# Neighbourhood attention: turning and scaling the probabilities in one product with a diagonal matrix

## The diff under test

VectorE no longer scales the probabilities. It scales the rows of the identity by the reciprocal sums, which makes a diagonal 128x128 matrix for each head of the round, in two buffers in a part of the arena that is free by then. TensorE multiplies each 128x128 piece of the unscaled probabilities, as weights, with that matrix, so that the result is turned and scaled. The diagonal matrix's buffer makes VectorE wait for the turns of two rounds before.

```diff
-    PR2, PT2 = 10240, 12288
+    PR2, PT2, SCALES = 10240, 12288, 27648
...
             step(dve.reciprocal(small[:, o + 6:o + 8], small[:, o + 4:o + 6]))
             settle()
+            if n >= 2:
+                dve.wait_ge(transposed, before + 2 * (n - 2) + 2)
             for i in range(2):
-                p = A(PR2 + (n % 2) * 1024 + i * 512, 512)
-                dve.tensor_scalar(p, p, small[:, o + 6 + i:o + 7 + i], None, MUL).then_inc(probs_ready, 1)
+                dve.tensor_scalar(A(SCALES + (2 * (n % 2) + i) * P, P), ident[:, :], small[:, o + 6 + i:o + 7 + i], None,
+                                  MUL).then_inc(probs_ready, 1)
...
                 for kt in range(4):
-                    last = pe.transpose(banks[2 + i][:, kt * P:(kt + 1) * P],
-                                        A(PR2 + (n % 2) * 1024 + i * 512 + kt * P, P), ident[:, :])
+                    last = pe.matmul(banks[2 + i][:, kt * P:(kt + 1) * P],
+                                     A(PR2 + (n % 2) * 1024 + i * 512 + kt * P, P),
+                                     A(SCALES + (2 * (n % 2) + i) * P, P), start=True, stop=True)
                 last.then_inc(transposed, 1)
```

## The computation

```python
s_win = jnp.einsum('bjqhd,bjkhd->bhjqk', q_r, k_blk).astype(jnp.float32) * scale
s_win = jnp.where(mask, s_win + bias.astype(jnp.float32)[None], -jnp.inf)
s_ctx = jnp.einsum('bjqhd,bchd->bhjqc', q_r, k_c).astype(jnp.float32) * scale
p = jax.nn.softmax(jnp.concatenate([s_win, s_ctx], axis=-1), axis=-1).astype(v.dtype)
return (jnp.einsum('bhjqk,bjkhd->bjqhd', p[..., :nk], v_blk)
        + jnp.einsum('bhjqc,bchd->bjqhd', p[..., nk:], v_c))
```

## The kernel as it stood

| | |
|---|---|
| median of three runs | 3419.95 us (3419.45 to 3420.12) |
| profiled execution, its time | 3420.06 us |
| profiled execution, its span | 3418.3 us |
| TensorE busy over the span | 3371.3 us (99%) |
| VectorE, ScalarE busy over the span | 2956.4 us (86%), 2090.3 us (61%) |
| 2650 to 2700 us: TensorE, VectorE, ScalarE busy | 48.57, 43.23, 42.67 us of 50 |
| 2650 to 2700 us: granted TensorE clock, DMA share | 1.00, 0.04 |

### One profiled run, no edit

One profiled execution on the slowest core, in us unless ns is written; L12 is line 12 of the kernel. 1 busy time (PEld: TensorE's weight loads), 2 busy tenths in 40 slices (PEclk: granted clock), 3 DMA queues, 4 the chain that ended last, 5 costly groups with the idle time before them and its releaser, 6 DMA issues.

```text
span 3418.3 us, 63012 instructions
## 1 busy us (share of the span) xinstructions
PE 3371.3 (99%) x21598; PEld 3026.2 (89%) x21598; DVE 2956.4 (86%) x6356; ACT 2090.3 (61%) x4401; POOL 208.6 (6%) x373
## 2 busy tenths in 40 slices
PE   9999999999999999999999999999999999999998
PEld 6989999988888988999998888999988788889887
DVE  7886989989998887999998988898887888889877
ACT  5554569975555664559985556545554755556555
POOL 0000111100000000111110000000001000000000
PEclk9999999999999999999999999999999999999999
DMA  8677766678886748776668777787776188786674
GB/s 324 200 240 233 227 218 193 192 261 289 278 294 212 264 166 271 221 230 195 193 222 274 265 269 246 241 274 230 249 229 217 57 281 269 238 269 220 206 238 153
DMA packets 250728, 798.99 MB, mean 234 GB/s; under 512 B 31472, under 2 KB 64240, under 8 KB 250368
## 3 DMA queue, kind: packets, MB, share of 16 engines
q1 hardware_dynamic: 230832, 738.82, 66.0%
q0 software_dynamic: 19664, 57.37, 4.9%
HBM read 759.87 MB, written 36.20 MB: 233 GB/s over the span
## 4 chain that ended last, share of the span: by engine, by line
PE 86%; DVE 8%; DMA 2%; ACT 2%; issue 2%; SPq 0%; DVEq 0%; ACTq 0%
PE bank L2796 12%; PE bank L2798 11%; PE bank L2797 11%; PE bank L2818 9%; PE bank L2911 9%; PE bank L2912 8%; PE bank L2913 8%; PE bank L2819 5%; DVE wl L1512 2%; PE bank L3204 2%; PE bank L2821 1%; DMA raw<-stream 1%; ACT wh L902 1%; PE bank L3187 1%; PE bank L3055 1%
## 5 line engine op out<-in xcount | busy, mean ns | idle before, releaser
L902 ACT ACTIVATE wh<-raw 128x512 fp32r<-128x512 f32 x1916 | 1164.7, 629 | 795.6 <-PE bank L2913 339.4
L1512 DVE TENSOR_TENSOR wl<-raw,wh 128x512 fp32r<-128x512 f32 x1900 | 1257.3, 688 | 317.3 <-ACT wh L902 309.5
L2796 PE MATMUL bank<-XHL,wh 128*128 128x256 f32 x3104 | 887.9, 286 | 9.0 <-DVE wl L1512 4.0
L2798 PE MATMUL bank<-XHL,wl 128*128 128x256 f32 x3104 | 878.1, 283 | 0.0
L2797 PE MATMUL bank<-XHL,wh 128*128 128x256 f32 x3104 | 877.7, 283 | 0.0
L2796 PEld LDWEIGHTS bank<-XHL,wh 128*128 128x128 f32 x3104 | 593.0, 191 | 21.9 <-issue 5.4
L2797 PEld LDWEIGHTS bank<-XHL,wh 128*128 128x128 f32 x3104 | 593.6, 191 | 0.9
L2798 PEld LDWEIGHTS bank<-XHL,wl 128*128 128x128 f32 x3104 | 593.5, 191 | 0.0
L2911 PE MATMUL bank<-wh,AH 128*128 128x512 f32 x1464 | 574.0, 392 | 3.4 <-DVE wl L1512 0.9
L2912 PE MATMUL bank<-wl,AH 128*128 128x512 f32 x1464 | 570.6, 390 | 0.0
L2913 PE MATMUL bank<-wh,AL 128*128 128x512 f32 x1464 | 570.2, 389 | 0.0
(11 more groups left out here) (354 smaller groups left out, 4830.9 us busy)
## 6 DMA issues: line engine op xcount, KB each, us to landing
raw<-stream SPq DMA_DIRECT2D x1316, 512.0 KB, 4.5
side<-h_spill SPq DMA_DIRECT2D x256, 128.0 KB, 4.5
h_spill<-side POOLq DMA_DIRECT2D x252, 128.0 KB, 3.8
arena<-stream SPq DMA_DIRECT2D x24, 512.0 KB, 15.1
arena<-norm_rows POOLq DMA_DIRECT2D x40, 128.0 KB, 4.8
arena<-rpb POOLq DMA_DIRECT2D x16, 256.0 KB, 4.9
arena<-gate_spill POOLq DMA_DIRECT2D x10, 256.0 KB, 5.0
X<-x_t SPq DMA_DIRECT2D x2, 512.0 KB, 5.5
```

Of the source, the lines that this page charges most:

```text
L902: act.activation(wh[:, n % 4, :], raw[:, q % 4, HALF * half:HALF * (half + 1)], ACT.Copy).then_inc(hi_ready, 1)
L1512: tt_op(wl[:, n % 4, :], raw[:, q % 4, HALF * half:HALF * (half + 1)], wh[:, n % 4, :].bitcast(F32), SUB).then_inc(lo_ready, 1)
L2796: pe.matmul(out, wh[:, n % 4, a:b], moving_h, start=start, stop=False, skip_group_check=check)
L2798: return pe.matmul(out, wl[:, n % 4, a:b], moving_h, start=False, stop=stop, skip_group_check=check)
```

## Expected

The prediction took TensorE to bound the attention: 15 rounds of longer turns add 11.4 us, about 0.5 us at the start and 0.8 us near the end come back, summing to +10.1 us, 3430.0 us, range 3426.0 to 3435.0.

## On the chip

Run time stayed within half a per cent, up by 0.37%.

The changed kernel takes 3434.19 us (median of 6 runs, 3432.78 to 3435.98); the kernel before, run beside it, 3420.41 us (6 runs, 3419.45 to 3422.07). The ratio is 1.0037 with a 95% interval of 1.0027 to 1.0048: slower by 13.8 us by the medians.

A forecast was written before the change was run, and what follows sets the result against it.

The forecast's parts named there:

- TensorE sets the pace of the attention: Neighbourhood attention: TensorE runs back to back, 1.06 us scores, 1.02 us turning, 1.02 us values per round of two heads.
- VectorE's relief: Attention: each VectorE scaling shrinks from 484 ns to an estimated 250 ns, off the path in the steady rounds.
- A round's 8 turns become 16 instructions: Attention turns: an fp32 product runs as two instructions, a turn as one, so a round's 8 become 16.
- 16 instructions take 1.79 us: Attention turns: at 112 ns each, from the routing scores' fp32 products, 1.79 us against 1.02 us, 0.76 us more per round.
- 15 of 16 rounds count: Attention: the first turn falls in TensorE's wait for the second round's exponentials, so 15 rounds lengthen, 11.4 us.
- About 0.5 us at the start and 0.8 us near the end come back: Attention's ends: two scalings on the starting chain return about 0.5 us, the wait near the end about 0.8 us.
- The sum, +10.1 us: Whole kernel: +10.1 us, 3430 us, nothing given back downstream, since TensorE leads there too.
- The other side: Attention turns: product halves overlap at 64 ns an instruction, so turns cost nothing more, 3418.7 us; chance of same 0.12.

## Looking back

### Why the prediction was right in its cause, near in its sum, and wrong in two of its terms

The main cause of the measured slowdown is that a plain fp32 product of a 128x128 piece runs as two TensorE instructions and a turn as one, in rounds in which TensorE works without a pause (34.29 us busy of 34.29 us in the eleven middle rounds before). In every round of two heads the turns went from 8 instructions in 1.02 us to 16 in 1.98 us. With the turn replaced by a plain product with the identity, and VectorE's scaling left as it was, the kernel took 3434.04 us, as much as with the whole change (3434.19 us). With the product kept but made one instruction by operands rounded to fp32r, it took 3422.19 us against 3421.76 us before.

- *TensorE sets the pace of the attention, so VectorE's relief is worth almost nothing.* Right. With the diagonal matrices and the new wait, but the old turns, so that the probabilities stay unscaled, the round stayed at 3.11 us and the kernel took 3420.94 us against 3421.76 us: no difference beyond the interval. VectorE's scaling fell from 484 to 284 ns (I had estimated 250), off the path in the steady rounds. I had read its scaling as a link of the chain at the start alone; one of 0.50 us stood near the end too, and the 0.60 us by which the stage shrank in that kernel are 0.40 us at the start and 0.20 us there.
- *A round's 8 turns become 16 instructions.* Right: 256 instructions for 128 calls. Turning each piece twice instead, 16 turns a round, made nearly the same loss: 3433.07 us.
- *16 instructions take 1.79 us, at the 112 ns of the routing products.* Too small: 1.98 us, 124 ns each. The step that failed is this term's pace, 0.76 us more per round where 0.96 was measured. The 112 ns came from a run of 128 instructions, the 1.02 us from a group of 8. Turns in groups of 8 and of 16 take 1.02 and 1.90 us, which is 110 ns per instruction and 0.14 us for the group. For the 16 product instructions, 1.98 us less 16 times 112 ns leaves 0.19 us by the same reckoning. So I set a pace without the group's fixed part against a group that held it. What makes up that part was not tried.
- *15 of 16 rounds count.* One too many. The second round's turn falls in a wait too, that of the fifth round's scores for the third round's exponentials: up to the end of those scores the stage took 10.08 us before and 9.74 us after. So the longer turns of the first two rounds cost nothing and 0.34 us was gained. That leaves 14 rounds of 0.96 us, 13.4 us.
- *About 0.5 us at the start and 0.8 us near the end come back.* 0.34 us at the start, and at the end 0.94 us, as the wait for VectorE's last scalings is gone: from the last scores the turns and values follow without a gap.
- *The sum, +10.1 us, nothing given back downstream.* Nothing was given back, and the sum was too small. The stage grew by 12.08 us: 0.34 us less at the start, 10.48 us more in the eleven rounds between (34.29 to 44.77 us), 1.94 us more at the end (7.95 to 9.89 us: three turns' 2.88 us less the wait's 0.94 us). Behind the stage both executions have 720.84 us. The two sizing errors, 0.2 us too little in a round and one round too many, partly cancelled, which is luck: 11.4 us of added turns were forecast, and 14 rounds of 0.96 us make 13.4 us. The medians differ by 13.8 us, with an interval of 9.2 to 16.4 us (the ratio's interval times 3420 us). 12.08 us lies in it; the remaining 1.7 us is not told apart from scatter ahead of the stage. In 22 other runs the kernel before had a median of 3421.76 us, and 12.4 us separate the changed kernel from that.
- *The other side, the instructions of a product overlapping as in the values, whose weights have 64 columns and which follow at 64 ns.* It did not come: with 128 columns of weights the instructions follow one another at 124 ns.

The Trainium skill, page "Perfetto Trace Analysis", section "Transposes", asks that a logical transpose be done as a transpose and not as a standard matmul. By that rule the time goes up here, and the traces agree: 1.02 against 1.98 us a round. The Trainium skill, page "TensorE: Matmul & The Clock Gate", section "Terms", calls the transpose mode 4 times faster for FP32; here, in groups of 128x128 pieces, it was 1.9 times faster (1.98 / 1.02), and the measurement decides.

### What to carry to other kernels

Folding a scaling into a transpose costs nothing on paper, but in fp32 it trades one TensorE instruction for two (in fp32r, with rounded operands, one for one: 1.04 against 1.02 us for 8); do it in fp32 only where TensorE waits, and count the instructions in the trace of a like product before. Moving work off VectorE pays only as far as VectorE stands on the chain, here 0.6 us of the 52 us stage. When two prices are subtracted, take both from groups of the same length, since a short group carries a fixed part that a long run does not show.

### What had not been expected of the hardware

An fp32r product of 128 columns was no faster than one of 256: 8 of them took 1.04 us in the attention, 130 ns each, while the projection's fp32r products of 256 columns follow at 0.12 us in long runs. If the group of 8 holds the 0.14 us of fixed part that a group of turns has, 112 ns of the 130 are pace (an estimate), still about that of twice the columns. It is also no faster than one of the two instructions of an fp32 product of 128 columns (1.98 us / 16 = 124 ns), so fp32r saved the second instruction and nothing more. Whether the weight loads or the columns set those 130 ns was not tried.
